# Gated one-hots of the spreading stage made per token with per-partition scalars

## The edit

For every token the row one-hot and its product with a gate half become one VectorE operation: compare the 128 key numbers with the token's row number (a per-partition scalar), then multiply by the gate value (another). This is done twice per token, once with the whole scaled gate `gt`, which the f16 output rounds to its high half, and once with the low half `gl`. `hot_r`, its drain and the two products over 16 tokens go; the column one-hot stays as it was. `row`, `gt` and `gl` are f32 with one value per token, and the copies before a block shrink accordingly.

```diff
@@ -1290,9 +1290,8 @@
         wh, wl = weights.high, weights.low
         ident, iota = s.sb("ident", [P, P]), s.sb("iota", [P, KEYS], F16)
         picks = s.sb("picks", [P, LAST + 1 - GB, 3 * HK])
-        col = s.sb("col", [P, 2, P, 2], F16)
-        gt, gh, gl = s.sb("gt", [P, P]), s.sb("gh", [P, P, 2], F16), s.sb("gl", [P, P, 2], F16)
-        hot_r = s.sb("hot_r", [P, BT, KEYS], F16)
+        row, col = s.sb("row", [P, P]), s.sb("col", [P, P, 2], F16)
+        gt, gh, gl = s.sb("gt", [P, P]), s.sb("gh", [P, P], F16), s.sb("gl", [P, P])
         hot_c = s.sb("hot_c", [P, 2, BT, KEYS], F16)
         hot_h, hot_l = s.sb("hot_h", [P, 2, BT, KEYS], F16), s.sb("hot_l", [P, 2, BT, KEYS], F16)
         gbuf = ahead.room[:].rearrange("p (u i t) -> p u i t", u=2, i=KEYS)
@@ -1461,14 +1460,13 @@
                 def columns(n):
                     i = n - GB
                     dve.wait_ge(pickT_full, i + 1)
-                    chosen = ps[:, 2, 0:2 * P].rearrange("p (c t) -> p c t", c=2)
-                    dve.tensor_copy(col[:], chosen.unsqueeze(3).broadcast_to([P, 2, P, 2]))
                     dve.tensor_scalar(gt[:], ps[:, 2, 2 * P:3 * P], SG, None, ALU.mult)
+                    dve.tensor_copy(row[:], ps[:, 2, 0:P])
+                    dve.tensor_copy(col[:], ps[:, 2, P:2 * P].unsqueeze(2).broadcast_to([P, P, 2]))
                     dve.drain().then_inc(pickT_read, 1)
-                    scaled = gt[:].unsqueeze(2).broadcast_to([P, P, 2])
-                    dve.tensor_copy(gh[:], scaled)
-                    dve.drain()
-                    dve.tensor_tensor(gl[:], scaled, gh[:], ALU.subtract)
+                    dve.tensor_copy(gh[:], gt[:])
+                    dve.drain()
+                    dve.tensor_tensor(gl[:], gt[:], gh[:], ALU.subtract)
                     dve.drain()
 
                 def gating(m, part):
@@ -1494,11 +1492,12 @@
                     half, now = at % 2, slice(b * BT, (b + 1) * BT)
                     if at > 1:
                         dve.wait_ge(g_full, (at - 1) * G)
-                    dve.tensor_tensor(by_pair(hot_r[:]), numbers, spread(col[:, 0, now]), ALU.is_equal)
-                    dve.tensor_tensor(by_pair(hot_c[:, half]), numbers, spread(col[:, 1, now]), ALU.is_equal)
-                    dve.drain()
-                    dve.tensor_tensor(by_pair(hot_h[:, half]), by_pair(hot_r[:]), spread(gh[:, now]), ALU.mult).then_inc(hots_ready, 1)
-                    dve.tensor_tensor(by_pair(hot_l[:, half]), by_pair(hot_r[:]), spread(gl[:, now]), ALU.mult).then_inc(lows_ready, 1)
+                    dve.tensor_tensor(by_pair(hot_c[:, half]), numbers, spread(col[:, now]), ALU.is_equal)
+                    for hot, value, ready in ((hot_h, gt, hots_ready), (hot_l, gl, lows_ready)):
+                        for t in range(BT):
+                            token = slice(b * BT + t, b * BT + t + 1)
+                            op = dve.tensor_scalar(hot[:, half, t, :], iota[:], row[:, token], value[:, token], ALU.is_equal, ALU.mult)
+                        op.then_inc(ready, 1)
                     if at == 0:
                         for j in range(weights.PIECES):
                             weights.split_low(dve, j)
```

## The computation

```python
i1 = jnp.take_along_axis(si[:, :, 0], fi // PEER_TOPK, axis=-1)
i2 = jnp.take_along_axis(si[:, :, 1], fi % PEER_TOPK, axis=-1)
e = i1 * N_KEYS + i2
g = jax.nn.softmax(fv, axis=-1)
a = jax.nn.gelu(jnp.einsum('thkd,td->thk', u_tab[e], xb))
return jnp.einsum('thk,thkd->td', (g * a).astype(v_tab.dtype), v_tab[e])
```

## Where the time went without the edit

| | |
|---|---|
| median of three runs | 3500.32 us (3495.72 to 3500.78) |
| the profiled execution | 3505.27 us, its span 3502.9 us |
| mean granted TensorE clock | 0.938 of full speed |
| busy over the span: PE, DVE, ACT, POOL | 3079.2, 2453.4, 820.5, 1226.9 us |
| first `hot_r` of the stage starts | 1249.2 us |
| last `hot_l` of the stage starts | 1551.7 us |
| DVE 128x256 scaling by a constant out of PSUM (L316) | 415 ns |

### One profiled run, no edit

How to read it: one execution, slowest core, us unless ns; L and a number is a source line. 1 busy time by engine, 2 the same in 40 slices (tenths; PEclk the granted TensorE clock), 3 DMA queues, 4 the chain that set the end, 5 groups by cost and what they waited for, 6 DMA issues and landing times.

```text
span 3502.9 us, 52963 instructions
## 1 busy us (share of the span) xinstructions
PE 3079.2 (88%) x21424; PEld 2088.9 (60%) x21424; DVE 2453.4 (70%) x4417; ACT 820.5 (23%) x1175; POOL 1226.9 (35%) x867
## 2 busy tenths in 40 slices
PE   5799966489999637875899999999999999999995
PEld 2455565268887525553566666666666666666663
DVE  4111055238888868866888888888888888888875
ACT  3111023211221133431222222222222222222221
POOL 0000000022222000006666666666555555555533
PEclk9899977599999869987999999999999999999997
DMA  7211133556766359999999999899999988999972
GB/s 221 77 58 58 76 114 109 192 170 208 225 204 211 113 166 223 221 215 355 351 316 321 322 320 317 317 319 320 332 320 320 321 317 318 319 319 319 319 274 70
DMA packets 474271, 846.58 MB, mean 242 GB/s; under 512 B 242248, under 2 KB 270192, under 8 KB 470448
## 3 DMA queue, kind: packets, MB, share of 16 engines
q1 hardware_dynamic: 363456, 440.79, 38.3%
q0 software_dynamic: 110592, 402.70, 33.5%
HBM read 751.52 MB, written 93.19 MB: 241 GB/s over the span
## 4 chain that ended last, share of the span: by engine, by line
PE 54%; DVE 3%; DMA 2%; DVEq 2%; POOL 1%; issue 1%; ACT 0%; SPq 0%; POOLq 0%; ACTq 0%
PE experts_ps L1664 26%; PE experts_ps L1651 24%; PE spread_ps L1395 2%; POOL ahead_room L1736 1%; DVE spread_hot_r L1497 1%; DVE spread_hot_h L1500 1%; PE spread_ps L1419 1%; DVEq L1499 1%; DMA ahead_room<-in_u_rows,experts_place 1%; PE spread_ps L1420 1%; DMA scratch_g<-ahead_room 1%; PE spread_ps L1404 1%; DMA experts_yg<-scratch_base 1%; DMA spread_piece<-in_w_merge 0%; DVEq L1508 0%
## 5 line engine op out<-in xcount | busy, mean ns | idle before, releaser
L1651 PE MATMUL experts_ps<-ahead_xh,experts_uh 128*128 128x352 f16 x2048 | 644.5, 315 | 49.1 <-DVE experts_ul L1755 49.1
L1736 POOL DMA_INDIRECT ahead_room<-in_u_rows,experts_place x384 | 562.5, 1465 | 349.4 <-DVE experts_dot L1775 246.9
L1736 POOL DMA_INDIRECT ahead_room<-in_v_rows,experts_place x384 | 504.9, 1315 | 410.5 <-DVE experts_yg L1780 325.6
L1664 PE MATMUL experts_ps<-experts_hh,experts_vh 128*128 128x352 f16 x2048 | 641.0, 313 | 7.1 <-DVE experts_vl L1760 7.1
L1651 PE MATMUL experts_ps<-ahead_xl,experts_uh 128*128 128x352 f16 x2048 | 644.3, 315 | 0.0
L1651 PE MATMUL experts_ps<-ahead_xh,experts_ul 128*128 128x352 f16 x2048 | 644.1, 315 | 0.0
L1664 PE MATMUL experts_ps<-experts_hl,experts_vh 128*128 128x352 f16 x2048 | 640.9, 313 | 0.0
L1664 PE MATMUL experts_ps<-experts_hh,experts_vl 128*128 128x352 f16 x2048 | 640.8, 313 | 0.0
L1775 DVE CUSTOM_DVE_ANT_0 ahead_room<-ahead_room,experts_xg 128x1024 f32<-128x1024 f32 x384 | 450.5, 1221 | 47.1 <-DMA experts_yg<-scratch_base 34.6
L1780 DVE SCALAR_TENSOR_TENSOR experts_yg<-ahead_room,experts_hs,experts_yg 128x1024 f32<-128x1024 f32 x384 | 469.8, 1280 | 0.1
L1708 ACT ACTIVATE experts_act_a<-experts_ps 128x704 f32<-128x704 f32 x128 | 96.8, 756 | 1286.2 <-PE experts_ps L1651 1286.2
(11 more groups left out here) (248 smaller groups left out, 4397.6 us busy)
## 6 DMA issues: line engine op xcount, KB each, us to landing
finish_wq<-in_wq SPq DMA_DIRECT2D x36, 2048.0 KB, 9.7
ahead_ut<-in_uT SPq DMA_DIRECT2D x128, 512.0 KB, 7.8
ahead_room<-in_v_slices SPq DMA_DIRECT2D x128, 512.0 KB, 6.7
scratch_g<-ahead_room SPq DMA_DIRECT2D x11, 4096.0 KB
experts_g<-scratch_g SPq DMA_DIRECT2D x128, 352.0 KB, 5.8
scratch_z<-project_z SPq DMA_DIRECT2D x10, 1984.0 KB, 7.1
project_piece<-in_w_in SPq DMA_DIRECT2D x30, 512.0 KB, 4.9
mix_za<-scratch_z SPq DMA_DIRECT2D x10, 960.0 KB, 5.7
```

What stands on the lines that cost most here:

```text
L1651: mm = pe.matmul(ps[:, 2 * (e % 2) + c, 0:CH], w[:, e % 2, k, :], x[:, k, c * CH:(c + 1) * CH], start=k == 0 and j == 0, stop=k == KT - 1 ...
L1664: mm = pe.matmul(ps[:, 4 + 2 * (w % 2) + c, 0:CH], v[:, w % 2, m, :], h[:, turn % 2, m, c * CH:(c + 1) * CH], start=m == 0 and j == 0, sto ...
L1736: pool.indirect_dma_start(fetched[:, slot], None, u_rows if q < HALF else v_rows, bass.IndirectOffsetOnAxis(ap=place[:, b, k:k + 1], axis= ...
```

## Timing with the edit

The kernel now needs 3.8% more time.

The changed kernel takes 3631.67 us (median of 4 runs, 3628.24 to 3633.16) against 3498.68 us before (4 runs, 3495.72 to 3500.78): a ratio of 1.0377, with a 95% interval of 1.0364 to 1.039, or 133 us more. It is slower, as forecast, and inside the forecast range.

The account below looks back on a forecast made before the run. VectorE was taken to bound the spreading stage, a batch growing from 4.9 to 8.3 us: 146 - 20 - 10, about 115 us more, so 3615 us, range 3560 to 3650.

Parts of the forecast that it names:

- What bounds the stage: Spreading stage, about 1247 to 1557 us: VectorE is the tighter engine, 36.79 us busy of 40 beside TensorE's 33.26.
- The cost of one operation: Each short VectorE operation: 187 ns plus 110 for two scalars, about 300, less 80 overlap: 0.22 us, 7.0 for 32.
- The extra work and what absorbed it: Spreading stage: 43 batches add 146 us of VectorE work; its idle time absorbs about 20, shorter copies under 2.
- The term that failed: End of the spreading stage: less backlog of stores of g before TensorE's first expert matmuls, 10 us allowed.
- The other side: Free scalars, operations 107 ns apart, batch 4.65 us, kernel about 3492 us; chance of faster by over 0.2%: 0.07.
- The middle way: Short operations in the spreading stage with half of the scalar cost hidden: about 3555 us; no chance of its own.

## Looking back

### Why the prediction was right

**The main cause.** The stage was bound by VectorE, and the change replaced three operations of 1.15 us each (start to start) by 32 that start 223 ns apart, so VectorE needs 8.45 us for a batch of 16 tokens instead of 4.90. More than half of the 223 ns is the price of the two per-partition scalars: with both made constants the same kernel starts one every 102 ns and takes 3492.6 us, with either one of them made constant 3550 us, with both read from tiles 3631.7 us. Each scalar costs about 60 ns per operation (187, 248, 306 ns long), and 1,408 operations carry two. The scalars are also the whole of the loss: without scalars from tiles a batch takes 4.58 us, a little less than before the change.

**What bounds the stage.** The prediction said VectorE, by 36.8 us busy of 40 beside TensorE's 33.3. That held. VectorE now works 39.5 of 40 us, and the kernel's time follows its time per batch: batches of 4.58, 6.52, 7.92 and 8.45 us (both scalars constant; one constant; both from tiles over 64 keys; both from tiles over 128) went with kernels of 3492.6, 3550, 3607.1 and 3631.7 us. TensorE's granted clock in that stretch went from 0.96 to 0.83 of its full 2.4 GHz, a mix of its two levels (2.4 and 1.2), while its busy time fell from 33.3 to 25.5 us of 40; it was off the path, and VectorE waited for it only 0.4 us in the whole stage.

**The cost of one operation.** It was put at about 300 ns, 220 apart: 187 ns for the form with constants, and some 55 ns for each scalar. Measured were 306 and 223. The 55 ns came from a pair that does not isolate the scalar: 344 ns for an f32 operation out of PSUM with a scalar from a tile, 292 ns for an f16 operation in SBUF without one. That this pair gave nearly the right price was partly luck, but the trace before has a pair of one operation, type, size and memory, and it says the same, 1280 - 1226 = 54 ns (the first has a scalar from a tile, the second a constant):

```profile
L1780 DVE SCALAR_TENSOR_TENSOR experts_yg<-ahead_room,experts_hs,experts_yg 128x1024 f32<-128x1024 f32 x384 | 469.8, 1280 | 0.1
...
L1486 DVE SCALAR_TENSOR_TENSOR spread_x<-spread_tg,spread_x 128x1024 f32<-128x1024 f32 x9 | 11.0, 1226 | 0.7
```

The assumption that the scalars' cost is fixed and adds up was the weak link, because 306 ns is also near the 292 ns of that f16 operation with constants, which has the same size and another form. It held: over 64 instead of 128 keys the operations started only 17 ns closer, 0.26 ns per element, where the f32 operations out of PSUM before show (415 - 284) / 128 = 1.02 ns per element:

```profile
L316 DVE TENSOR_SCALAR project_z<-project_ps 128x256 f32<-128x256 f32 x8 | 3.3, 415 | 0.0
...
L315 DVE TENSOR_SCALAR project_z<-project_ps 128x128 f32<-128x128 f32 x8 | 2.3, 284 | 0.0
```

The Trainium skill, in "VectorE: DVE Perf Modes", the section on the perf-mode tier table, lists `tensor_scalar` on bf16 data in SBUF at four times the basic rate. This trace agrees for f16 (0.26 ns beside 1.02), and shows that scalars from tiles do not take the rate away. The same page's section on the TRN2 errata says that operations reading SBUF pay a fixed extra latency per instruction, so that many small tiles pay it many times. The kernel with half the width agrees in that most of the time is fixed (223 to 206 ns); no run here shows where the fixed part comes from.

**The extra work and what absorbed it.** The sum had 3.4 us for each of 43 batches, 146 us, less 20 us that VectorE's idle time would take up, less 10 us at the end. The traces show 3.55 x 43 = 153 us; 25.4 us absorbed, since VectorE's waits for TensorE went from 25.8 to 0.4 us; and 1.3 us from shorter copies at five later blocks. 153 - 25.4 - 1.3 is 126 us, and the stretch from the second batch's first operation to the end of the last grew from 271.2 to 397.1 us, by 125.9. The forecast work was 7 us too small and the forecast absorption 5 us too small, so that the two errors nearly cancelled; that part of the closeness is luck.

**The term that failed.** The prediction took off 10 us because a slower stage leaves a smaller backlog of stores of g at the start of the expert stage. The traffic before the end did ease (ScalarE waited 12.2 us for stores of g before and not at all after), but nothing was returned. TensorE's waits for the first expert weights were 49.1 and 7.1 us before, 50.6 and 6.0 after, and the first loads of g were issued 21.2 us after the last store of g both times:

```profile
1535.90 20.29 SPq L1364 DMA_DIRECT2D scratch_g<-ahead_room  x2
1558.59 16.40 SPq L1601 DMA_DIRECT2D experts_place<-scratch_place  x1
...
1577.01 0.88 SPq L1596 DMA_DIRECT2D experts_g<-scratch_g  x2
```

```profile
1643.98 35.89 SPq L1363 DMA_DIRECT2D scratch_g<-ahead_room  x2
1682.26 16.39 SPq L1600 DMA_DIRECT2D experts_place<-scratch_place  x1
...
1700.70 0.96 SPq L1595 DMA_DIRECT2D experts_g<-scratch_g  x2
```

(Above, timelines of the queue that issues DMAs, before and after. The first line of each is two stores of g, the second issued at its end, at 1555.8 and 1679.5 us; the last line is the first load of g.) The last 4 MB store is issued only when the last batch is done, however slow the batches are, and issuing the DMA behind it took 16.4 us in both runs. With both scalars, one or none made constant, or half the width, it is the same: over the six kernels the stretch of batches varied from 265 to 397 us, the issue took 16.4 to 16.8 us, and TensorE's two waits summed to 55.0 to 57.4 us. Why that issue takes so long was not isolated; that a slower stage does not shorten it is shown. Without that term the prediction would have been 3625 us.

**Profile and median.** The two profiled spans differ by 123.5 us, the medians by 133. The spans add up: 125.9 in the stage, 3.7 us less before its second batch, 1.3 more behind it. The rest is within the scatter between executions: the profiled one of before took 3505.27 us, 6.6 above the median, and that of after 3628.24, 3.4 below.

**The other side.** The strongest way to a faster kernel that the prediction named was free scalars, operations 107 ns apart and an end at 3492 us. The kernel with constants in their place did just that, 102 ns apart and 3492.6 us, so the condition was the right one, and it is the two scalars that keep it from being met. The middle way, half of the scalars' cost hidden behind the neighbouring operation and 3555 us, is out too: each scalar moves the starts apart by the full 60 ns (102, 162.5, 223).

### What to carry to other kernels

Before one long VectorE operation is split into many short ones with per-partition scalars, price the short one as a fixed part plus the scalars: here 102 ns start to start for 128 f16 elements with constants, and about 60 ns more for each scalar read from a tile. A batch of three 2048-element operations at 1.15 us beats 32 such operations (7.1 us) easily; with one scalar each the 32 still lose (5.2 us), and only without any do they about break even (3.3 us). When the work of the binding engine grows, subtract only the idle time that its own waits show, and count on no return in a later stage unless the trace shows that its waits depend on how fast the earlier stage ran.

### What the runs showed of the hardware

- A per-partition scalar has a price of its own on VectorE, the same for either operand and additive: 187 ns with none, 248 with one, 306 with two, each over 128 f16 elements.
- It does not hide behind the operation before: starts lie 102, 162.5 and 223 ns apart, the same 60 ns steps.
- It does not take away the fast f16 rate: 0.26 ns per element with two scalars, where f32 operations out of PSUM show 1.02.
- All of these scalars were f32; whether f16 ones are cheaper was not tried.
